# Sparse attention of sample tokens: alternating value products, mask and maximum in one operation, a load in three steps

**Profiler page.** The page is one execution under the profiler, slowest core; times in us unless marked ns, Lnnn a source line. Parts: engine busy times, 40 slices in busy tenths (PEclk is TensorE's granted clock), DMA queues, the critical chain, the costliest instruction groups (busy, mean ns, idle before and its releaser), DMA issues. The chain is left out here.

```text
span 2970.3 us, 45276 instructions
## 1 busy us (share of the span) xinstructions
PE 2485.7 (84%) x17958; PEld 2220.2 (75%) x17958; DVE 1526.9 (51%) x2501; ACT 1063.7 (36%) x1922; POOL 37.1 (1%) x24
## 2 busy tenths in 40 slices
PE   6998677999694677869998944899989996678998
PEld 6886545999692676349997944599979885548998
DVE  3352644654564632776545463476453425635655
ACT  3221433543343222035434422165343213415543
POOL 0000000000000000000000040000000000000000
PEclk9798888999897877569999977599999897788999
DMA  6531553455241000024553401255535335263552
GB/s 229 189 89 49 199 176 130 161 164 165 83 131 50 5 2 33 15 75 157 165 168 115 149 0 34 87 167 164 165 119 194 125 108 173 78 204 126 164 167 90
DMA packets 108978, 361.07 MB, mean 122 GB/s; under 512 B 12773, under 2 KB 13669, under 8 KB 105189
## 3 DMA queue, kind: packets, MB, share of 16 engines
q1 hardware_dynamic: 106468, 354.02, 36.3%
q10 hardware_dynamic: 2304, 4.20, 0.4%
HBM read 346.20 MB, written 28.61 MB: 126 GB/s over the span
## 5 line engine op out<-in xcount | busy, mean ns | idle before, releaser
L301 PE MATMUL bank<-uh,parts 128*128 128x288 f32 x1856 | 554.4, 299 | 30.2 <-DVE ul L355 30.2
L593 DVE TENSOR_TENSOR parts<-ring,parts 128x1024 fp32r<-128x1024 f32 x328 | 401.0, 1225 | 338.9 <-ACT parts L523 338.9
L302 PE MATMUL bank<-ul,parts 128*128 128x288 f32 x1856 | 550.5, 297 | 0.0
L303 PE MATMUL bank<-uh,parts 128*128 128x288 f32 x1856 | 548.5, 296 | 0.0
L523 ACT ACTIVATE parts<-ring 128x1024 fp32r<-128x1024 f32 x328 | 345.8, 1058 | 496.9 <-issue 241.8
L301 PE MATMUL bank<-hidden_high,parts 128*128 128x288 f32 x1280 | 383.7, 300 | 34.2 <-DVE hidden_low L647 34.2
L302 PE MATMUL bank<-hidden_low,parts 128*128 128x288 f32 x1280 | 381.7, 298 | 0.0
L303 PE MATMUL bank<-hidden_high,parts 128*128 128x288 f32 x1280 | 380.2, 297 | 0.0
L301 PEld LDWEIGHTS bank<-uh,parts 128*128 128x128 f32 x1856 | 350.8, 189 | 31.9 <-DVE ul L355 31.5
L303 PEld LDWEIGHTS bank<-uh,parts 128*128 128x128 f32 x1856 | 352.4, 190 | 0.0
L302 PEld LDWEIGHTS bank<-ul,parts 128*128 128x128 f32 x1856 | 351.3, 189 | 0.4
(11 more groups left out here) (490 smaller groups left out, 3825.7 us busy)
## 6 DMA issues: line engine op xcount, KB each, us to landing
ring<-in_wts SPq DMA_DIRECT2D x428, 512.0 KB, 3.5
xp<-in_cmp SPq DMA_DIRECT2D x112, 256.0 KB, 3.0
raw<-in_slc SPq DMA_DIRECT2D x64, 256.0 KB, 3.6
shared<-in_slc SPq DMA_DIRECT2D x64, 256.0 KB, 3.4
out_win_out<-in_win SPq DMA_DIRECT2D x16, 1016.0 KB
raw<-in_winT SPq DMA_DIRECT2D x8, 1024.0 KB, 6.5
shared<-in_winT SPq DMA_DIRECT2D x8, 1024.0 KB, 6.6
w<-in_w SPq DMA_DIRECT2D x2, 2048.0 KB, 8.1
```

The source lines that it names most:

```text
L301: pe.matmul(out, wh, src_h(k), start=(start and k == 0), stop=False)
L302: pe.matmul(out, wh, src_l(k), start=False, stop=False)
L303: mm = pe.matmul(out, wl, src_h(k), start=False, stop=(stop and k == 7))
L593: dve.tensor_tensor(parts[:, n % NHIGH, 1, :], ring(ch, first + n), parts[:, n % NHIGH, 0, :].bitcast(F32), ALU.subtract).then_inc(s["spli ...
```

**Starting point.**

| | before |
|---|---|
| time, median of 3 runs | 2973.45 us |
| profiled execution, span | 2970.3 us |
| busy share of the span: PE, DVE, ACT | 84%, 51%, 36% |
| first layer's stage, first compressed scores of pairs 0, 1, 2, 3 | 392.2, 415.72, 442.00, 468.94 us |
| the same stage, last products of pair 3 / turning of its output | 495.49 / 497.77 us |
| granted TensorE clock, 392 to 415.7 / 441 to 467 us | 0.86 / 0.80 |
| DMA share, 441 to 467 / 467 to 495 us | 0.74 / 0.00 |

**Reference program.**

```python
s = einsum('btghd,bcgd->bghtc', qg, kcmp) * scale        # 32 compressed blocks
p_cmp = softmax(s);  o_cmp = einsum(p_cmp, vcmp)
imp = sum(p_cmp over the heads of a group)               # importance of each block of 64 keys
sel = top_k(score(imp), 16)                              # 16 of 17 blocks
o_slc = softmax(qr . k of the chosen blocks) . v         # 1024 old keys in 8 pages, and the new ones
o_win = softmax(qr . k of the window) . v                # 512 old keys, and the new ones
o = o_cmp * g0 + o_slc * g1 + o_win * g2
```

**Patch.** The load of a pair is issued in the order window blocks, pages 0 to 3 of both sequences, pages 4 to 7 of both, with a semaphore for each of the three, and TensorE waits for each part where it needs it. The scores of the new tokens come before the first of these waits. The window's value products are issued behind the first group of transposes, and all value products alternate the two sequences, which write rows 0 to 63 and 64 to 127 of a bank. On VectorE a move out of the bank, its mask and the maximum are one operation, the maximum being carried from one to the next; the copies of the compressed scores and of the window's unmasked keys take their maximum with them. The mask of the selection's new tokens moves ahead of the choice of blocks.

```diff
--- before.py
+++ after.py
@@ -240,7 +240,7 @@
 
         self.loaded = [ctx.enter_context(nc.semaphore(f"loaded{j}")) for j in range(SLOTS)]
         self.cmp_loaded = [ctx.enter_context(nc.semaphore(f"cmp_loaded{j}")) for j in range(2)]
-        self.pair_loaded = [ctx.enter_context(nc.semaphore(f"pair_loaded{j}")) for j in range(2)]
+        self.pair_loaded = [[ctx.enter_context(nc.semaphore(f"pair_{part}_loaded{j}")) for part in ("win", "first", "last")] for j in range(2)]
         self.w1_loaded = ctx.enter_context(nc.semaphore("w1_loaded"))
         self.nsa_done = 0
 
@@ -1782,12 +1782,15 @@
 
 def load_pair(ch, sp, n_, dst, pt, bp):
 
+    win, first, last = ch.pair_loaded[bp % 2]
     for b2 in range(2):
-        b = 2 * bp + b2
-        for j in range(NPG):
-            page = sp.value_load(pt[0:1, b * NPG + j:b * NPG + j + 1], min_val=0, max_val=79)
-            sp.dma_start(dst[:, b2, j, :].unsqueeze(1), ch.dram[f"slc{n_}"][bass.ds(page, 1), :, :].rearrange("a p c -> p a c")).then_inc(ch.pair_loaded[bp % 2], 16)
-        sp.dma_start(dst[:, b2, NPG:, :], ch.dram[f"winT{n_}"][b]).then_inc(ch.pair_loaded[bp % 2], 16)
+        sp.dma_start(dst[:, b2, NPG:, :], ch.dram[f"winT{n_}"][2 * bp + b2]).then_inc(win, 16)
+    for half, landed in enumerate((first, last)):
+        for b2 in range(2):
+            for j in range(4 * half, 4 * half + 4):
+                at = (2 * bp + b2) * NPG + j
+                page = sp.value_load(pt[0:1, at:at + 1], min_val=0, max_val=79)
+                sp.dma_start(dst[:, b2, j, :].unsqueeze(1), ch.dram[f"slc{n_}"][bass.ds(page, 1), :, :].rearrange("a p c -> p a c")).then_inc(landed, 16)
 
 
 def load_cmp(ch, sp, n_, xp, pt, c, first=0, last=CPG):
@@ -2363,6 +2366,8 @@
 
                     def turn_out(bp):
                         pe.wait_ge(s["combined"], bp + 1)
+                        if bp:
+                            pe.wait_ge(s["o_copied"], 4 * bp)
                         for hp in range(2):
                             mm = pe.transpose(ch.bank[6][:, 256 + hp * P:256 + (hp + 1) * P], o32[:, hp * P:(hp + 1) * P], ch.c("ident"))
                         mm.then_inc(s["o_turned"], 1)
@@ -2381,19 +2386,24 @@
                         if bp:
                             turn_out(bp - 1)
 
-                        pe.wait_ge(ch.pair_loaded[bp % 2], 16 * 18 * (2 * nsa_before + bp // 2 + 1))
+                        turn = 2 * nsa_before + bp // 2 + 1
+                        win_loaded, first_loaded, last_loaded = ch.pair_loaded[bp % 2]
+                        for br in range(2):
+                            for b2, hp, rows in parts:
+                                pe.matmul(ch.bank[3][rows, br * NS:(br + 1) * NS], lr(b2, hp), knew[:, br, hp, :], start=True, stop=True)
+                        pe.wait_ge(win_loaded, 16 * 2 * turn)
                         for b2, hp, rows in parts:
-                            for br in range(2):
-                                pe.matmul(ch.bank[3][rows, br * NS:(br + 1) * NS], lr(b2, hp), knew[:, br, hp, :], start=True, stop=True)
                             mm = pe.matmul(ch.bank[2][rows, :], lr(b2, hp), kvp[:, b2, NPG:NT, hp * P:(hp + 1) * P], start=True, stop=True)
                         mm.then_inc(s["win_done"], 1)
                         pe.wait_ge(s["pcs_done"], bp + 1)
                         pe.matmul(ch.bank[5][:, P:P + NCS], ch.c("groupsum"), pcs[:, :], start=True, stop=True).then_inc(s["imp_done"], 1)
                         for x in range(2):
+                            pe.wait_ge((first_loaded, last_loaded)[x], 16 * 8 * turn)
                             for b2, hp, rows in parts:
                                 mm = pe.matmul(ch.bank[x][rows, :], lr(b2, hp), kvp[:, b2, 4 * x:4 * x + 4, hp * P:(hp + 1) * P], start=True, stop=True)
                             mm.then_inc(s["s_done"], 1)
 
+                        win, slc, cmp = ch.bank[6], ch.bank[7], ch.bank[7]
                         for j in range(4):
                             pe.wait_ge(s["exp_done"], 3 * bp + (2 if j == 0 else 3))
                             if j >= 2:
@@ -2403,22 +2413,22 @@
                                        else (ps[:, PAST:], pw[:, WIN:], pcs[:, :])[m])
                                 mm = pe.transpose(ch.bank[4 + j % 2][0:(P if j < 3 else NS), m * P:(m + 1) * P], src, ch.c("ident"))
                             mm.then_inc(s["pt_done"], 1)
-
-                        if bp:
-                            pe.wait_ge(s["o_copied"], 4 * bp)
-                        win, slc, cmp = ch.bank[6], ch.bank[7], ch.bank[7]
-                        pe.wait_ge(s["pt_copied"], 4 * bp + 1)
-                        for b2, rows in seqs:
-                            for t in range(NPG, NT):
-                                pe.matmul(win[rows, 0:2 * P], pT2[:, t, rows], kvp[:, b2, t, 2 * P:], start=(t == NPG), stop=False)
-                        pe.wait_ge(s["pt_copied"], 4 * bp + 3)
-                        for b2, rows in seqs:
-                            for t in range(NPG):
+                            if j == 0:
+                                pe.wait_ge(s["pt_copied"], 4 * bp + 1)
+                                for t in range(NPG, NT):
+                                    for b2, rows in seqs:
+                                        pe.matmul(win[rows, 0:2 * P], pT2[:, t, rows], kvp[:, b2, t, 2 * P:], start=(t == NPG), stop=False)
+
+                        for t in range(NPG):
+                            if t % 4 == 0:
+                                pe.wait_ge(s["pt_copied"], 4 * bp + 2 + t // 4)
+                            for b2, rows in seqs:
                                 pe.matmul(slc[rows, 0:2 * P], pT2[:, t, rows], kvp[:, b2, t, 2 * P:], start=(t == 0), stop=False)
                         pe.wait_ge(s["pt_copied"], 4 * bp + 4)
+                        for out, j in ((slc, 0), (win, 1)):
+                            for b2, rows in seqs:
+                                pe.matmul(out[rows, 0:2 * P], pTn[:, j, rows], vtok[0:NS, 2, 2 * j:2 * j + 2, :].rearrange("p a c -> p (a c)"), start=False, stop=True)
                         for b2, rows in seqs:
-                            for out, j in ((slc, 0), (win, 1)):
-                                pe.matmul(out[rows, 0:2 * P], pTn[:, j, rows], vtok[0:NS, 2, 2 * j:2 * j + 2, :].rearrange("p a c -> p (a c)"), start=False, stop=True)
                             mm = pe.matmul(cmp[rows, 2 * P:4 * P], pTn[:, 2, rows], vcs[:, 2 * bp + b2, :], start=True, stop=True)
                         mm.then_inc(s["pv_done"], 1)
                     turn_out(DB // 2 - 1)
@@ -2464,11 +2474,12 @@
                 def _(dve):
                     step = Steps(dve, s["dve"])
                     bias = lambda j: step(dve.tensor_scalar(hs[:, 3 + j:4 + j], hs[:, j:j + 1], -SCALE, None, ALU.mult), s["shifted"])
+                    moved = lambda out, src, mask, before, after: dve.tensor_tensor_reduce(
+                        out, src, mask, 1.0, NEG if before is None else hs[:, before:before + 1], ALU.add, ALU.max, hs[:, after:after + 1])
                     for bp in range(DB // 2):
                         dve.wait_ge(s["cs_done"], bp + 1)
 
-                        step(dve.tensor_copy(pcs[:, :], ch.bank[5][:, 0:NCS]))
-                        step(dve.tensor_reduce(hs[:, 0:1], pcs[:, :], AX.X, ALU.max))
+                        step(dve.tensor_scalar(pcs[:, :], ch.bank[5][:, 0:NCS], 1.0, NEG, ALU.mult, ALU.max, accum_out=hs[:, 0:1]))
                         bias(0)
                         dve.wait_ge(s["exp_done"], 3 * bp + 1)
                         step(dve.reciprocal(hs[:, 9:10], hs[:, 6:7]))
@@ -2477,11 +2488,11 @@
 
                         dve.wait_ge(s["win_done"], bp + 1)
                         new = ch.c("newok")[:, bp * NS:(bp + 1) * NS]
-                        dve.tensor_copy(pw[:, DT:WIN], ch.bank[2][:, DT:WIN])
-                        dve.tensor_tensor(pw[:, 0:DT], ch.bank[2][:, 0:DT], ch.c("winold"), ALU.add)
-                        step(dve.tensor_tensor(pw[:, WIN:], ch.bank[3][:, NS:2 * NS], new, ALU.add))
-                        step(dve.tensor_reduce(hs[:, 2:3], pw[:, :], AX.X, ALU.max))
+                        step(dve.tensor_scalar(pw[:, DT:WIN], ch.bank[2][:, DT:WIN], 1.0, NEG, ALU.mult, ALU.max, accum_out=hs[:, 14:15]))
+                        step(moved(pw[:, 0:DT], ch.bank[2][:, 0:DT], ch.c("winold"), 14, 15))
+                        step(moved(pw[:, WIN:], ch.bank[3][:, NS:2 * NS], new, 15, 2))
                         bias(2)
+                        step(moved(ps[:, PAST:], ch.bank[3][:, 0:NS], new, None, 14))
 
                         dve.wait_ge(s["imp_done"], bp + 1)
 
@@ -2495,14 +2506,12 @@
                         if bp == 0:
                             step(dve.memset(sel[:, 2, 0:1], 0.0))
                             step(dve.memset(sel[:, 2, 15:16], 0.0))
```

(8 more changed lines are left out.)

**Forecast.** No engine is full; each pair's serial chain, 27 us, and the arrival of the next pair's keys set the time. 67 us saved in eight pairs, less 12 us of load waits, net about 55 us: 2918 us, range 2903 to 2940.

**After the run.** The edit saved 2.2% of the run time.

The changed kernel takes 2908.3 us, the median of 4 runs (2907.62 to 2911.28), beside 2973.65 us before on the same chip: a ratio of 0.9779, 95% interval 0.9765 to 0.9793, 65 us less. The prediction was 2918 us with a range of 2903 to 2940.

The account below looks back on a forecast made before the run.

Parts of the forecast that it names:

- shorter pairs: Both layers' stage, eight pairs: 6.6 us from TensorE's products and 1.8 us from VectorE, 8.4 us a pair, 67 us together.
- waits for loads: Pairs 1 to 3 of each layer should still wait some 2 us each for the last pages, 12 us in all.
- products that alternate two sequences: TensorE's value products: 32 selection products shrink from about 6.2 to 3.5 us a pair, the last 12 gain 0.5 us.
- the place of the window's products: TensorE: the 16 window products, about 3.4 us a pair, move into the gap before the exponential of the selection scores.
- the combined VectorE operations: VectorE: separate reductions go into the 0.69 us moves ahead of them; 1.8 us a pair counted, all on the chain.
- the 21.6 us of the forecast: Issuing queue: a pair's load takes 18.1 us to issue and about 3.5 us more to land.
- A pair's chain: Serial chain of one pair, window scores to value products: from 27 us in steady state down to about 18.5 us.

**Why the prediction was right, and ten microseconds short of the saving.**

The change saved 65 us (2973.65 to 2908.3 us; ratio 0.9779), where 55 us were forecast: 67 us from shorter pairs, less 12 us of waits for loads. **The main cause is the value products on TensorE.** With their new order and place alone (and the small scores of the new tokens ahead of the wait for the load) the kernel took 2936.79 us, 37 us less. With the load in three steps as well it took 2915.4 us, and with VectorE's combined operations, the whole change, 2908.3 us. The load in three steps alone was worth 5 us (2969.09 us). So the products shorten the chain, the load lets the shorter chain run, and VectorE adds the last 7 us.

**Right: products that alternate two sequences run at nearly twice the rate.** The forecast read this from the seam where, before, the window's second sequence met the selection's first: two products started in each 0.21 us, because they write different halves of the bank's rows. In the changed kernel 32 such products take 3.67 us, 0.115 us each (3.5 us were forecast); with the sequences one after the other again they took 6.32 us at the same granted clock, and the kernel 28 us more. From the first product behind the transposes to the pair's last, TensorE needed 11.5 us before (457.42 to 468.94) and 5.0 us after (423.97 to 429.02): 6.5 us a pair, 6.6 forecast. The Trainium skill, "TensorE: Matmul & The Clock Gate", section "Part 3: Packing small matmuls — row/col tiling", states that products whose outputs lie in different column groups of the array run concurrently; the 3.67 us against 6.32 us agree with it.

**Right: the place of the window's products.** Behind the first transposes they fill a gap in which TensorE waited 4.40 us for the selection's exponential; 0.64 us of that wait are left. With these 16 products back behind all transposes the kernel took 2925.47 us, 17 us more: TensorE idled for 3.27 us again, and the 16 products, now on the path, took 3.05 us instead of 1.95 us.

**Right: the combined VectorE operations cost little more than move and mask did.** 0.75 us and an accumulator read of 0.08 us replace 0.69 us and their share of a reduction of 1.25 us. From the window's move to the last bias, pair 1 took 6.28 us before (420.43 to 426.71) and 4.79 us after (415.82 to 420.61); with 0.2 us at the compressed scores that is 1.7 us, 1.8 forecast. It counts only in part: undone in the changed kernel it cost 7 us, not 14, and 3.4 us of the difference are waits for pages that then vanish; with the load in its old order it was worth 0.9 us (2936.79 against 2935.9 us), less than either run varies.

**Too large: the waits for the load.** Forecast were 12 us, some 2 us in each of pairs 1 to 3 of both layers, named beside 18.1 us of issue and 3.5 us to land but not added up from them. In the trace TensorE waits for pages in three of the six pairs, 3.4 us in all. The second half of pair 2's pages was there 23.8 us after the issue of the load began (412.98 to 436.81), later than the 21.6 us of the forecast, at 93 to 96% of the transfer engines' time, against 71 to 73% before; but a pair asks for these pages only 5.8 us after its own start (429.02 to 434.80), and in pairs 1 and 3 of the first layer they were there. Without the three steps the waits eat far more: the changed kernel with the old load took 2935.9 us, with 22.8 us of waits in its trace, so that 27.6 of the 65 us hang on the steps, although they save only 5 us in the kernel before.

**Not in the sum: the granted clock, which gave in some pairs and took in others.** A pair's chain was forecast at 18.5 us. Over the eight pairs the mean is 18.6 us, 18.2 without the waits, so the forecast was close; but the pairs lie between 16.7 and 22.5 us. Pair 1 of the first layer, at a granted clock of 1.00, took 16.69 us against 26.94 us for pair 2 before, at 0.81: 10.2 us less, of which the products are 6.5 and VectorE 1.7 us. Most of the rest lies in two stretches. From the selection's transposes to the first product behind them it was 2.62 us before (454.80 to 457.42) and 1.85 us after (422.12 to 423.97). From the window scores to the products of importance behind them it was 2.22 us before (444.61 to 446.83) and 1.12 us after (414.62 to 415.74), part of which is the new tokens' scores, now issued earlier. Eight transposes took 1.09 us there, nine before took 2.27 us. The Trainium skill, "TensorE: Matmul & The Clock Gate", section "Part 1: The HAM clock gate (the "warmup" mystery)", names two levels, 1.2 GHz and 2.4 GHz, the higher one after activity; the trace's 1.09 us for eight transposes against 2.27 us for nine before fits the two.

Other pairs lost by the clock. Measured against 16.7 us, the pairs of both layers lost 15 us, of which only 3.4 us are waits for pages. In pair 2 of the first layer the window's 16 products took 3.68 us instead of 1.95 us, and the clock had fallen ahead of the wait; pair 3 ran at 0.82 with no wait for a transfer. Over the whole stage the granted clock was 0.82 in the first layer and 0.81 in the last before, 0.80 and 0.84 after. So the 65 us do not come from the clock, and what made it fall in these pairs isn't shown.

The sum as the trace has it: the eight pairs took 208.4 us before and 148.8 us after, 59.6 us less. Without the waits that is 63 us where 67 were forecast (the forecast took every pair for 27 us, and pair 0 of the first layer took 23.5; it also counts 12 transposes a pair where the trace has 15, on which no term rests), less 3.4 us of waits where 12 were forecast. So the saving was forecast too low because the waits were put 8.6 us too high, and an overrated chain made up for 4 us of it. 65 us is the difference of the medians; beyond the 60.8 us of the profiled execution no trace shows it.

What stays open: with the old load in the changed kernel the times run from 2928.84 to 2937.09 us, and only the shortest has a trace. Why the others are longer isn't known.

**What to carry to other kernels.**

Products that fill only half of the output rows should alternate the two halves from one instruction to the next; look for the seams in the trace where it already happens by chance, and read the rate there. When a chain gets shorter, ask at once which transfer was just in time before: here three steps of a load that saved 5 us while the chain was long were worth 28 us once it was short. Work that is moved into an idle gap of TensorE comes off the path; here that was worth 17 us. And a pair in which the granted clock is 1.00 is not the mean pair: compare the clock over the whole stage before a gain is put down to it.

**What the runs showed of the hardware that was not expected.**

Before the change, products started out of program order, by the starts in the trace. All 16 window products stand ahead of the selection's in the program; yet a selection product (L2417) started at 460.77 us and window products (L2413) at 460.98, 461.19 and 461.41 us. The overlap was short: once the seam was past, 29 products in a row took 5.62 us. The Trainium skill, "TensorE: Matmul & The Clock Gate", section "The mechanism", says that matmuls start strictly in order; these rows of the trace do not agree, and the measurement decides. The short overlap doesn't replace the alternation in the program, which saved 28 us.
